# Two-layer hybrid trunk with a mixture of experts: the router fed from raw rows, and the first two expert blocks built by products with 0/1 matrices

## The edit

The squares are added while the projection still runs, and six of the eight raw logit products move into it. The norm's factor per token is applied to the logits afterwards, and to the token rows after their transposition (`shift_tokens`, with the shift vector broadcast from DRAM), so no normalized `hT` is made: ScalarE writes `xT` times the scale only. The token transposes stand ahead of the ranks on TensorE, and the three modulation groups of layer 1 between the ranks and the slot products. The first two blocks are no longer gathered from DRAM: VectorE builds a 0/1 matrix per chunk of 128 tokens (`hot_first`), and TensorE multiplies the token rows with it, 5 chunks by 8 feature slices, 256 columns each. The later blocks three and four are still gathered, and the rest still go through `xs`.

```diff
 # SyncE
+                need(mod2_ready, 1)
+                for i in range(2):
+                    dst = bass.AP(tensor=shift_rows, offset=(l * 2 + i) * D, ap=[[1, P], [P, KD], [1, 1]])
+                    sp.dma_start(dst, mod[:, 24:24 + KD, i:i + 1], allow_slow_non_contiguous=True).then_inc(shift_moved.sem, 16)
+                need(shift_moved, 32)
+                need(mixc_ready, 4)
+                for i in range(2):
+                    src = bass.AP(tensor=shift_rows, offset=(l * 2 + i) * D, ap=[[0, P], [1, D]])
+                    sp.dma_start(shift_row[i], src).then_inc(shift_moved.sem, 16)
...
 # TensorE
                 for m in range(KD):
                     gg = G_OUT + m
+                    if m == 5:
+                        for k in range(4):
+                            raw_logits(k)
+                    if m == KD - 1:
+                        for k in range(4, 6):
+                            raw_logits(k)
...
-                mm(bank(4), ones, hT[:, 0, 0:TS], start=True, stop=True)
-                mm(bank(5, TC), ones, hT[:, 0, TS:T], start=True, stop=True).then_inc(norm_ss.sem, 1)
+                for k in range(6, KD):
+                    raw_logits(k)
+                need(sq_added, KD - 2)
+                mm(ps[:, 2048:2048 + NCH], zero[:, :], cst[:, C_ONE:C_ONE + NCH], start=True, stop=False)
+                for t in range(NCH):
+                    mm(ps[:, 2048 + t:2049 + t], rst[:, tokens(t)], cst[:, C_ONE:C_ONE + 1], start=False, stop=False)
+                need(sq_ready, 2 * KD)
+                for t in range(NCH):
+                    ins = mm(ps[:, 2048 + t:2049 + t], squares[1][:, tokens(t)], cst[:, C_ONE:C_ONE + 1], start=False, stop=t == NCH - 1)
+                ins.then_inc(norm_ss.sem, 1)
...
-                if l == 0:
-                    mod_rows(13, 7)
-                    mod_turn(13, later_rows[1], 3200)
+                for c_ in range(NCH):
+                    if c_ >= 2:
+                        need(ht_raw, c_ - 1)
+                    for k in range(KD):
+                        if c_ == 0:
+                            need(h_ready, KD + k + 1)
+                        o = 1024 * (c_ % 2) + P * k
+                        ins = turn(ps[:, o:o + P], hT[:, k, c_ * P:(c_ + 1) * P], ident)
+                    ins.then_inc(ht_turned.sem, 1)
                 need(sel_ready, 1)
...
+                if l == 0:
+                    mod_rows(13, 4)
+                    need(ht_raw, NCH)
+                    mod_rows(14, 2)
+                    mod_turn(13, later_rows[1], 3200)
+                    mod_rows(15, 3)
+                    mod_turn(14, later_rows[0], 3208)
+                    mod_turn(15, later_rows[1], 3216)
                 need(sel_ready, 2)
...
-                need(xf_loaded[0], 16)
-                turn_block(0)
-                need(xf_loaded[1], 16)
-                turn_block(1, 2048)
+                need(ht_raw, NCH)
+                for b in range(4):
+                    mm(bank(b), zero[:, :], hreg[:, 0:512], start=True, stop=False)
+                for c_ in range(NCH):
+                    need(sel_ready, 3 + c_)
+                    need(ht_copied, c_ + 1)
+                    for k in range(KD):
+                        ins = mm(ps[:, 2 * P * k:2 * P * (k + 1)], htok[:, c_, :].rearrange("p (m k) -> p k m", k=KD)[:, k], hot_first[:, c_],
+                                 start=False, stop=c_ == NCH - 1 and k % 2 == 1)
+                ins.then_inc(xg_turned.sem, 2)
+                need(xg_copied, 2)
+                pair(0)
...
 # VectorE
+                def shift_tokens(c_):
+                    need(ht_raw, c_ + 1)
+                    need(shift_moved, 64)
+                    V.scalar_tensor_tensor(htok[:, c_, :], htok[:, c_, :], r_col[:, c_:c_ + 1], shift_row[c_ // 4], ALU.mult, ALU.add)\
+                        .then_inc(ht_copied.sem, 1)
+
+                for c_ in range(2):
+                    shift_tokens(c_)
                 need(ranks, 1)
...
+                for c_ in range(2, NCH):
+                    shift_tokens(c_)
+                need(ranks, 2)
+                V.tensor_copy(idx[:, :], ps[:, 3072:3076]).then_inc(slots_ready.sem, 1)
+                row_numbers = route_c[:, X_ROW:X_ROW + P]
+                step(V.tensor_scalar(row_, sl, -float(P), None, ALU.add))
+                for c_ in range(NCH):
+                    V.tensor_scalar(hot_first[:, c_, 0], row_numbers, sl[:, c_:c_ + 1], None, ALU.is_equal)
+                    step(V.tensor_scalar(hot_first[:, c_, 1], row_numbers, row_[:, c_:c_ + 1], None, ALU.is_equal))
+                    V.scalar_tensor_tensor(hot_first[:, c_, 0], row_numbers, sl[:, NCH + c_:NCH + c_ + 1], hot_first[:, c_, 0],
+                                           ALU.is_equal, ALU.add)
+                    V.scalar_tensor_tensor(hot_first[:, c_, 1], row_numbers, row_[:, NCH + c_:NCH + c_ + 1], hot_first[:, c_, 1],
+                                           ALU.is_equal, ALU.add).then_inc(sel_ready.sem, 1)
...
 # ScalarE
+                def scaled_tokens():
+                    need(mod2_ready, 1)
+                    for k in range(KD):
+                        need(gemm_out[k % 2], (G_OUT + k) // 2 + 1)
+                        if k >= 3:
+                            need(sq_added, k - 2)
+                        A_(squares[0 if k == 0 else 1 + (k + 1) % 2], xT[:, k, :], ACT.Square).then_inc(sq_ready.sem, 1)
+                        A_(hT[:, k, 0:TS], xT[:, k, 0:TS], ACT.Copy, scale=A[1][:, k, 0:1])
+                        A_(hT[:, k, TS:T], xT[:, k, TS:T], ACT.Copy, scale=A[1][:, k, 1:2]).then_inc(h_ready.sem, 1)
...
 # GpSimd
-                need(norm_r, 2)
-                for k in range(4, KD):
-                    G.tensor_tensor(hT[:, k, :], xT[:, k, :], rst, ALU.mult).then_inc(norm_xp.sem, 1)
...
-                first_rows_of(0)
-                first_rows_of(1)
+                first_rows_of(2)
+                first_rows_of(3)
                 for c_ in range(NCH):
...
-                settle(xg_turned, 1)
-                first_rows_of(2)
-                settle(xg_turned, 2)
-                first_rows_of(3)
```

More of the change, by code:

```diff
@@ L77 @@
 PRM_DMAS = 17
-ACT_STEPS, DVE_STEPS, POOL_STEPS = 11, 224, 5 * 30
+ACT_STEPS, DVE_STEPS, POOL_STEPS = 11, 225, 5 * 30
 R_BMOD, R_G1, R_G2, R_CW, R_CB = 0, 48, 56, 64, 126
@@ L190, in build @@
     gc_rows = nc.dram_tensor("gc_rows", (L, 2, 8 * NCH, P), F32, kind="Internal")
+    shift_rows = nc.dram_tensor("shift_rows", (L, 2, D), F32, kind="Internal")
     diag_own = nc.dram_tensor("diag_own", (L, NCH, P, P), F32, kind="Internal")
@@ L265, in build @@
         cdec = carve(40)
+        squares = [rst, tmp_reg[:, 0:T], tmp_reg[:, T:2 * T]]
+        r_col = st[:, 0:NCH]
+        shift_row = [zs[:, :, :].rearrange("p a b -> p (a b)")[:, D * i:D * (i + 1)] for i in range(2)]
         def gslot(s):
@@ L373, in build @@
         zflat = zs[:, :, :].rearrange("p a b -> p (a b)")
+        hot_first = mixA[:, :, :].rearrange("p t n -> p (t n)")[:, 0:2 * T].rearrange("p (c b m) -> p c b m", c=NCH, b=2)
         xg = [tflat[:, D * i:D * (i + 1)] for i in range(2)]
@@ L416, in build @@
         norm_r = signal("norm_r", 2)
-        norm_x = signal("norm_x", KD + 4)
-        norm_xp = signal("norm_xp", KD - 4)
-        sq_sum = signal("sq_sum", 1)
+        norm_x = signal("norm_x", KD)
+        sq_added = signal("sq_added", 6)
+        shift_moved = signal("shift_moved", 64)
+        ht_raw = signal("ht_raw", NCH)
         route_loaded = signal("route_loaded", 16)
@@ L497, in build @@
         logits = signal("logits", 1)
[L498 to L502, removed]
+        rt_in = signal("rt_in", 2)
+        rt_exp = signal("rt_exp", 2)
+        sel_ready = signal("sel_ready", 2 + NCH)
         ranks = signal("ranks", 2)
@@ L510, in build @@
         xg_loaded = [signal(f"xg_loaded{i}", 16 * (NPAIR - 1), 16) for i in range(2)]
-        xf_loaded = [signal(f"xf_loaded{i}", 32) for i in range(2)]
+        xf_loaded = [signal(f"xf_loaded{i}", 16) for i in range(2)]
         xg_turned = signal("xg_turned", NBLK + 2, 2)
@@ L1166, in mix, with raw_logits @@
                     return (dnT[:, 4 + k, 0:TS], dnT[:, 4 + k, TS + DPAD:DLEN])
+                def raw_logits(k):
+                    need(mod2_ready, 2)
+                    need(gemm_out[k % 2], (G_OUT + k) // 2 + 1)
+                    j = slice(32 * (k % 4), 32 * (k % 4) + 32)
+                    mm(ps[j, 3072:3072 + TS], wrA[:, 0, k, :], xT[:, k, 0:TS], start=k < 4, stop=k >= 4)
+                    ins = mm(ps[j, 3072 + TS:3072 + T], wrA[:, 1, k, :], xT[:, k, TS:T], start=k < 4, stop=k >= 4)
+                    if k == KD - 1:
+                        ins.then_inc(logit_rows.sem, 1)
                 for m in range(KD):
                     gg = G_OUT + m
+                    if m == 5:
[4 more added lines that the diff above has]
+                            raw_logits(k)
                     if m % 4 == 0:
```

(83 more changed lines are left out.)

## The program it belongs to

```python
def rmsnorm(x, g):
    return x * lax.rsqrt(jnp.mean(x * x, axis=-1, keepdims=True) + EPS) * g

def modulated_norm(x, g, shift, scale):
    return rmsnorm(x, g) * (1 + scale) + shift

# per layer
xs = xs + ga1 * (mixers @ w_out[l])
xs = xs + ga2 * hierarchical_moe(modulated_norm(xs, g_norm2[l], sh2, sc2), ...)

def hierarchical_moe(x, wg, bg, we, be, w1, w3, w2):
    pg = softmax(x @ wg + bg)                      # 4 groups, take the best one
    le = (x @ we + be)[the chosen group]           # 4 experts in it, take the best two
    gates = softmax weights of the two, times pg
    hid = silu(x @ w1[e]) * (x @ w3[e])
    y = sum over the two experts of gate * (hid @ w2[e])
```

## The kernel as it stood

| what | value |
|---|---|
| median of 3 runs | 1743.92 us (1742.61 to 1746.83) |
| span of the profiled execution | 1734.3 us |
| TensorE matmul busy | 1519.5 us, 88% |
| VectorE busy | 748.1 us, 43% |
| ScalarE busy | 452.7 us, 26% |
| GpSimd busy | 249.3 us, 14% |
| up products (L1259) | 238.4 us, 544 records |
| down products (L1274) | 122.3 us, 272 records |
| transposes of gathered blocks (L1243) | 43.9 us, 304 records; TensorE idle before them 23.1 us, ended by the gather |

### Profiler output for the unedited kernel

How to read it: one execution, slowest core, us unless ns; L and a number is a source line. 1 busy time by engine, 2 the same in 40 slices (tenths; PEclk the granted TensorE clock), 3 DMA queues, 4 the chain that set the end, 5 groups by cost and what they waited for, 6 DMA issues and landing times. The chain is left out here.

```text
span 1734.3 us, 22640 instructions
## 1 busy us (share of the span) xinstructions
PE 1519.5 (88%) x8517; PEld 955.1 (55%) x8517; DVE 748.1 (43%) x1564; ACT 452.7 (26%) x887; POOL 249.3 (14%) x450
## 2 busy tenths in 40 slices
PE   6899999968979969999589999997888894899993
PEld 3555565548875544545355556655777553445443
DVE  2279633646752240111345984265576325011116
ACT  2211323352312131222141122334331203122212
POOL 0211200034520040000220000002453002200002
PEclk9899999968999969999799999996899997899996
DMA  9369975842321269999441205283313303999965
GB/s 335 124 189 293 253 221 184 298 93 36 55 98 61 97 229 375 362 371 360 185 168 49 97 25 158 80 317 86 53 27 76 112 0 156 374 394 365 369 243 193
DMA packets 112942, 327.82 MB, mean 189 GB/s; under 512 B 15205, under 2 KB 27815, under 8 KB 98007
## 3 DMA queue, kind: packets, MB, share of 16 engines
q1 hardware_dynamic: 79056, 250.23, 42.1%
q0 software_dynamic: 14080, 53.48, 9.6%
q10 hardware_dynamic: 19718, 22.92, 3.9%
HBM read 254.51 MB, written 68.13 MB: 186 GB/s over the span
## 5 line engine op out<-in xcount | busy, mean ns | idle before, releaser
L835 PE MATMUL ps<-hreg,ring 128*128 128x512 f32 x768 | 398.0, 600 | 5.6 <-ACT hreg L1441 5.6
L836 PEld LDWEIGHTS ps<-hreg,ring 128*128 128x128 f32 x768 | 147.1, 192 | 185.9 <-issue 185.9
L1259 PE MATMUL ps<-ring,tok 128*128 128x512 f32 x544 | 238.4, 596 | 0.3 <-issue 0.2
L1259 PEld LDWEIGHTS ps<-ring,tok 128*128 128x128 f32 x544 | 104.0, 192 | 131.3 <-issue 131.3
L836 PE MATMUL ps<-hreg,ring 128*128 128x128 f32 x768 | 148.3, 275 | 0.0
L1274 PE MATMUL ps<-ring,work 128*128 128x512 f32 x272 | 122.3, 592 | 0.0
L2344 DVE TENSOR_TENSOR work<-work,ps 128x256 f32<-128x256 f32 x34 | 14.3, 422 | 249.7 <-ACT work L1752 249.7
L835 PEld LDWEIGHTS ps<-hreg,ring 128*128 128x128 f32 x768 | 117.6, 193 | 7.5 <-issue 7.4
L1900 DVE SCALAR_TENSOR_TENSOR mixA<-cin_reg,small,mixA 128x655 f32<-128x655 f32 x120 | 107.1, 895 | 0.0
L2348 DVE COPY zs<-ps 128x1024 f32<-128x1024 f32 x34 | 41.6, 1224 | 120.8 <-PE ps L1274 120.8
L1914 DVE SCALAR_TENSOR_TENSOR tmp_reg<-mixb_reg,small,tmp_reg 128x642 f32<-128x642 f32 x96 | 84.7, 882 | 0.0
(11 more groups left out here) (367 smaller groups left out, 2474.3 us busy)
## 6 DMA issues: line engine op xcount, KB each, us to landing
ring<-in_w SPq DMA_DIRECT2D x102, 1024.0 KB, 9.0
ring<-in_w_mod SPq DMA_DIRECT2D x23, 2048.0 KB, 10.2
ring<-in_w_in SPq DMA_DIRECT2D x12, 2048.0 KB, 14.9
ys<-zs ACTq DMA_DIRECT2D x34, 512.0 KB, 7.8
tok<-xs SPq DMA_DIRECT2D x30, 512.0 KB, 11.3
xs<-zero POOLq DMA_DIRECT2D x8, 1792.0 KB, 19.7
ys<-zero POOLq DMA_DIRECT2D x8, 1664.0 KB, 18.3
ring<-diag_own SPq DMA_DIRECT2D x80, 128.0 KB, 5.2
```

Of the source, the lines that this page charges most:

```text
L835: mm(o[:, 0:TS], lhs(k), rhs(k)[:, 0:TS], start=k == 0, stop=k == nk - 1)
L836: ins = mm(o[:, TS:T], lhs(k), rhs(k)[:, TS:T], start=k == 0, stop=k == nk - 1)
L1259: ins = mm(bank(2 + q), xgT[q][:, k, :], w, start=k == 0, stop=k == KD - 1)
```

## Timing with the edit

New time over old: 1.0075, so slower.

The changed kernel takes 1757.82 us (median of 7 runs, 1749.42 to 1763.30); the kernel before, run beside it, 1743.92 us. The ratio is 1.0075, 95% interval 1.0054 to 1.0097: slower by about 13 us.

What follows compares the result with a forecast made beforehand. No engine was taken as full; the chain from the output projection to the first expert block was taken to decide. Losses of about 7 us in layer 1 and 1.5 in layer 2 gave 1743.9 + 7 + 1.5 = 1752.4 us, range 1741 to 1760.

Steps and rivals of the forecast that it cites:

- The router starts about 5.5 us earlier on the same clock: Head of the chain: full norm and copies of eight normalized slices leave it, so the router starts about 5.5 us earlier.
- TensorE pays for the moved logits either way: Output projection: six of eight raw logits move into it, about 2 us that TensorE pays before and after the change.
- The token transposes ahead of the ranks give back about 1 us: Between router and slots: the token transposes now precede the ranks, which costs about 1 us of the head's gain.
- Layer 2 loses 1 to 2 us: Layer 2 up to its first up product: new chain 25 us against about 16, ending near even, 1 to 2 us later.
- the 3.6 us for scale and shift: Part of the gather's replacement: scale and shift of the last three token chunks on VectorE, about 3.6 us.
- the old chain, put at 14.5 to 16 us: Layer 2 before the change: gather and its transposes 14.5 us; the new chain's 25 was set against about 16.
- Forty products at 0.43 us and 2 us for a cold start, 19.4 us: 0/1 products on TensorE: forty of 256 columns, 17.4 us, plus about 2 us for coming out of idleness.
- Group 15 holds the slot products back, and layer 1 loses 7 us: Layer 1: the third modulation product's 7.8 us weight load comes late; matrices held some 12 us, about 6 net; loss about 7.
- The later blocks are paced by TensorE, so delays persist: Expert blocks after the first: TensorE-paced, so the layers' delays of 7 and 1.5 us reach the kernel time.
- The other side, 1736 us, with the load hidden: Modulation load hides, head saves 9 us per layer, both layers gain some 4 us: 1736 us; faster by over 0.3% had 0.12.

## Looking back

### Why the prediction was right in direction and range, and short in size

Forecast were 1752 us, range 1741 to 1760, slower with 0.68; measured were 1757.8. Direction and range held, but the loss was put at 8.5 us and is some 13, and it was put almost wholly into layer 1 and is shared by both.

**The main cause of the slowdown is twofold.** In layer 2 the 0/1 products with their fill (the products of zeros that start their accumulators) take longer than the gather that they replace: from the slot products to the first up product 31.9 us instead of 19.7, against 8.1 us won ahead of them. In layer 1 the slot products additionally wait behind modulation group 15, whose weights are loaded too late: they start 25.3 us after the router instead of 14.4. With the gather put back and modulation group 13 multiplied ahead of the token transposes, so that group 15's load starts earlier, and everything else of the change left in, the kernel took 1744.2 us, 0.9985 of the kernel before beside it (0.9959 to 1.0011), where the whole change took 1.0075. Either repair alone left it at 1.0016 (0.9993 to 1.0039; the gather) and 1.0029 (1.0000 to 1.0057; the load); in the traces the gather repaired layer 2 alone, by 7.0 us, and the earlier load layer 1 alone, by 8.2.

- *The router starts about 5.5 us earlier on the same clock:* right. It starts 6.2 us behind the last raw logits instead of 14.3, and 2.4 of the 8.1 are paid in the projection: 5.7 net. That TensorE pays for the moved logits either way is not quite so: the eight took 2.5 us together, but split into parts 2.4 inside the projection and 2.4 behind it.
- *The token transposes ahead of the ranks give back about 1 us:* this failed. From the router arithmetic to the slot products layer 2 took 14.19 us instead of 14.42.
- *Layer 2 loses 1 to 2 us:* this step failed; it lost 6.2. The new chain was put at about 25 us (scale and shift, first 0/1 matrix, products, cold start, copy) and took 31.9 from the slot products to the first up product: 4.3 until the fill begins, 6.3 of fill, 19.3 of 0/1 products and 2.0 of copies. The fill had no term in the sum; 4.7 us of it lie behind the end of the first 0/1 matrix (1487.69 - 1482.96). The slot products, after 6.4 us of idleness, run at half clock: 4.4 us instead of 2.4. The copies took 2.0 us where 1.2 were put. In the other direction, the 3.6 us for scale and shift cost nothing more, as VectorE did them beside the slot products, and the old chain, put at 14.5 to 16 us, took 19.7 over the same distance. The terms as they were written also make 2.5 us (25 - 16 - 5.5 - 1), not 1 to 2.
- *Forty products at 0.43 us and 2 us for a cold start, 19.4 us:* the size is right by luck, the reason wrong. They run at full clock behind the fill and take 19.3 us because each weight load reads every eighth f32 column: 0.336 us instead of 0.190. With neighbouring columns they took 17.4 us. The Trainium skill, SBUF — State Buffer, section "Door 1", says that an access that crosses to a new 16-byte line pays a penalty; eight f32 are 32 bytes, and the trace agrees as far as it goes, 0.336 against 0.190. Other distances were not run.
- *Group 15 holds the slot products back, and layer 1 loses 7 us:* the mechanism is right and the loss near, 8.0 us, but in part by luck, as a sum of two errors. The delay was larger than the 6 us net that were forecast: 10.9, because the 6.0 us wait is followed by products and turns at half clock, 7.2 us instead of 3.9; the slot products began 17.6 us behind the ranks where 12 were put. The second error gave some of it back:
- *The later blocks are paced by TensorE, so delays persist:* right in layer 2, where the first pair took 22.95 us against 23.04. In layer 1 it failed: before, ScalarE was still issuing parameter loads of the next layer when the first up products were done, TensorE waited 3.1 us for it, and the pair took 28.2 us; behind a later start it took 22.95, which gives back 5.2 us. Besides that wait, 1.8 us of the 5.2 are the up products themselves, 15.8 us before, at a granted clock of 0.68 at first, and 14.0 after. With the gather put back alone the pair even took 34.95 us, and all of the 12 us won at its start were gone.
- *The other side, 1736 us, with the load hidden:* with group 13 multiplied earlier, so that the load was hidden, the kernel took 1750.7 us, 0.29% above the kernel before (interval 0.00 to 0.57%).

TensorE's clock is a cause within both halves. Seven useless products per layer that bridge the idle stretches brought the kernel to 1748.5 us, 1.0019 of the kernel before (0.9994 to 1.0044), where it was at 1.0075 (1.0054 to 1.0097) without them. What the 0/1 products would take with TensorE kept busy, group 13 earlier and neighbouring columns together was not run.

The Trainium skill, TensorE: Matmul & The Clock Gate, section "What's actually happening", describes two states of the array, 1.2 GHz as the one that follows idleness and 2.4 GHz for a busy one. The trace agrees, with a granted clock of 0.50 behind the 6 us wait and 1.00 in the 0/1 products. In the run with the useless products the fill had a granted clock of 0.67 although TensorE had not been idle before it; what ran before it were slot products of four columns each.

### What to carry to other kernels

A product that replaces a gather has to be charged in full: the fill of its accumulators, the layout of its weights and the clock at which TensorE comes to it; here that was 9 us more than the gather in layer 2 (31.9 us from the slot products to the first up product, 22.7 with the gather put back). Before putting other work between two links of a chain, look at when its operands can be loaded: the load that was hidden behind the router became a 6 us wait once its release moved. And a gain at one station is worth only what is left at the next one: with the gather put back, 12 us at the first up product of layer 1 were nothing at the second pair, because ScalarE was issuing loads.

### What was unexpected of the hardware

- Weight loads of 128 columns taken at a distance of eight f32 took 0.336 us instead of 0.190, with TensorE at full clock, and then set the pace of 256-column products (19.3 instead of 17.4 us for forty).
- The price of a slow start moves rather than vanishes: with the fill moved ahead of the slot products, the 0/1 products of layer 2 took 21.0 us instead of 19.3 and the up products 15.7 instead of 14.0. Why the clock fell at these up products in some runs and not in others stays open.
- With the gather put back, two parameter loads of 64 KB each held ScalarE's issue in layer 1 for 9.53 and 3.71 us while indirect DMAs were in flight; in the changed kernel, whose issues came later, ScalarE was done with all of them 8.05 us after its last copy.
